# Squares of the last tile added on VectorE, one token sum on TensorE, and modulation parts placed 5, 2, 1 at four changes of stage

## The diff under test

VectorE now adds the square of the last tile to `sq_acc` as well, and TensorE makes one sum over the partitions, from `sq_acc`, in place of two. At the four turns (into the short convolution, the second and third feed-forward layers and the attention) five parts stand ahead of the sum, two between the sum and the spread, and one behind the spread; before it was the first sum, four parts, the second sum, two, the spread, two. The context tokens' squares ahead of the first feed-forward layer are summed in the same way.

```diff
-LATE_TURNS = {("ffn", 0): (0, 0, 4, None), ("sc", 0): (4, 2, 2, None), ("ffn", 1): (4, 2, 2, 8), ("ffn", 2): (4, 2, 2, None),
-              ("mla", 0): (4, 2, 2, 9)}
+LATE_TURNS = {("ffn", 0): (0, 0, 4, None), ("sc", 0): (5, 2, 1, None), ("ffn", 1): (5, 2, 1, 8), ("ffn", 2): (5, 2, 1, None),
+              ("mla", 0): (5, 2, 1, 9)}
...
-    def norm_sum(pe, m, width, last_tile):
-
-        pe.wait_ge(sq_ready, 2 * SQ_ROUND[m] + last_tile + 1)
-        last = sum_tokens(nt[:, 1, :] if last_tile else sq_acc, 0, width // P, not last_tile, last_tile == 1)
-        if last_tile:
-            last.then_inc(sum_ready, 1)
+    def norm_sum(pe, m, width):
+
+        pe.wait_ge(sq_ready, SQ_ROUND[m] + 1)
+        sum_tokens(sq_acc, 0, width // P, True, True).then_inc(sum_ready, 1)
...
-        if summed:
-            norm_sum(pe, m, width, 0)
         late_parts(pe, parts[0])
...
         if summed:
             keep_busy_until(pe, idle[0], GROUPS_BEFORE[key])
-            norm_sum(pe, m, width, 1)
+            norm_sum(pe, m, width)
         late_parts(pe, parts[1])
...
-        square = nc.vector.tensor_tensor(nt[:, k % 2, s_], h[:, k, s_], h[:, k, s_], ALU.mult)
+        step(nc.vector.tensor_tensor(nt[:, k % 2, s_], h[:, k, s_], h[:, k, s_], ALU.mult))
+        ins = nc.vector.tensor_tensor(sq_acc[:, s_], sq_acc[:, s_], nt[:, k % 2, s_], ALU.add)
         if k == KT - 1:
-            square.then_inc(sq_ready, 1)
-            return
-        step(square)
-        ins = nc.vector.tensor_tensor(sq_acc[:, s_], sq_acc[:, s_], nt[:, k % 2, s_], ALU.add)
-        if k == KT - 2:
             ins.then_inc(sq_ready, 1)
         else:
             step(ins)
...
-        pe.wait_ge(sq_ready, 2)
+        pe.wait_ge(sq_ready, 1)
         sum_tokens(sq_acc[:, L:T], 2, 2)
-        sum_tokens(nt[:, 1, L:T], 2, 2)
```

More of the change, by code:

```diff
@@ L856, in dve_square @@
             step(ins)
-    SQUARE_STEPS = 2 * (KT - 2)
+    SQUARE_STEPS = 2 * (KT - 1)
     SQ_ROUND = {}
```

## What the kernel has to compute

```python
def rms_norm(x, g):
    xf = x.astype(jnp.float32)
    y = xf * lax.rsqrt(jnp.mean(xf * xf, axis=-1, keepdims=True) + EPS)
    return (y * g.astype(jnp.float32)).astype(x.dtype)

def adaln_chunks(cond, w_mod, b_mod):
    m = jax.nn.silu(cond) @ w_mod + b_mod
    return jnp.split(m[:, None, :], N_MOD, axis=-1)

def pre(h, g, shift, scale):
    return rms_norm(h, g) * (1 + scale) + shift

def swiglu(h, w1, w3, w2):
    return (jax.nn.silu(h @ w1) * (h @ w3)) @ w2
...
        h_x = h_x + 0.5 * mx[2] * ffn1(pre(h_x, g_norm[i, 0], mx[0], mx[1]))
        nx = pre(h_x, g_norm[i, 1], mx[3], mx[4])
```

## Baseline

| what | value |
|---|---|
| time, median of 3 runs | 2280.69 us (2280.24 to 2281.05) |
| the profiled execution's own time | 2278.36 us |
| its span | 2276.2 us |
| granted TensorE clock, mean | 0.995 |
| TensorE busy | 2209.8 us (97%) |
| GpSimd busy | 1013.2 us (45%) |
| VectorE busy | 841.8 us (37%) |
| ScalarE busy | 792.9 us (35%) |

### Its profile

How to read it: one execution, slowest core, us unless ns; L and a number is a source line. 1 busy time by engine, 2 the same in 40 slices (tenths; PEclk the granted TensorE clock), 3 DMA queues, 4 the chain that set the end, 5 groups by cost and what they waited for, 6 DMA issues and landing times.

```text
span 2276.2 us, 37013 instructions
## 1 busy us (share of the span) xinstructions
PE 2209.8 (97%) x14686; PEld 1796.9 (79%) x14686; DVE 841.8 (37%) x1519; ACT 792.9 (35%) x1264; POOL 1013.2 (45%) x469
## 2 busy tenths in 40 slices
PE   6999999989999999999999999999999999899999
PEld 5789867778778888878878888887888887658999
DVE  4566556565511311344471131133122114662212
ACT  3445434433432132232233222223222222555443
POOL 0357622344344444434444444443444443305888
PEclk9999999999999999999999999999999999999999
DMA  8235476355443223325325323332433324304556
GB/s 284 93 103 158 134 265 218 142 200 187 175 150 118 93 93 94 99 76 175 94 70 168 104 93 93 94 97 80 171 94 93 93 93 133 105 19 122 185 185 185
DMA packets 90930, 297.55 MB, mean 131 GB/s; under 512 B 8992, under 2 KB 21664, under 8 KB 90400
## 3 DMA queue, kind: packets, MB, share of 16 engines
q1 hardware_dynamic: 90640, 295.05, 39.7%
q10 hardware_dynamic: 144, 0.34, 0.1%
HBM read 294.31 MB, written 1.05 MB: 130 GB/s over the span
## 4 chain that ended last, share of the span: by engine, by line
issue 55%; POOL 23%; PE 16%; DVE 2%; DMA 1%; ACT 1%; SPq 1%; POOLq 1%; DVEq 0%; ACTq 0%
POOL w_lo L575 23%; PE bank L603 3%; PE bank L607 3%; PE bank L604 3%; PE bank L647 2%; PE bank L1642 1%; PE bank L1653 1%; DVE gdn_outer L2012 1%; PE bank L1621 1%; PE bank L1095 1%; PE bank L1558 1%; DMA first_mods<-in_modstream 1%; DMA mod_raw<-in_modstream 0%; DVE gdn_outer L2014 0%; PE bank L1665 0%
## 5 line engine op out<-in xcount | busy, mean ns | idle before, releaser
L575 POOL TENSOR_TENSOR w_lo<-w_raw,w_hi 128x1024 fp32r<-128x1024 f32 x379 | 922.6, 2438 | 1083.6 <-ACT w_hi L867 1083.2
L603 PE MATMUL bank<-n_hi,w_lo 128*128 128x512 f32 (+1 forms) x2216 | 789.2, 356 | 9.0 <-POOL w_lo L575 5.5
L607 PE MATMUL bank<-n_lo,w_hi 128*128 128x512 f32 (+1 forms) x2216 | 781.8, 353 | 1.5 <-DVE n_lo L778 1.3
L604 PE MATMUL bank<-n_hi,w_hi 128*128 128x512 f32 (+1 forms) x2216 | 781.0, 352 | 0.0
L867 ACT CAST w_hi<-w_raw 128x1024 fp32r<-128x1024 f32 x383 | 401.2, 1049 | 757.8 <-PE bank L607 732.5
L603 PEld LDWEIGHTS bank<-n_hi,w_lo 128*128 128x128 f32 x2216 | 415.9, 188 | 87.2 <-issue 14.3
L607 PEld LDWEIGHTS bank<-n_lo,w_hi 128*128 128x128 f32 x2216 | 415.9, 188 | 67.9 <-DVE n_lo L778 2.5
L604 PEld LDWEIGHTS bank<-n_hi,w_hi 128*128 128x128 f32 x2216 | 416.1, 188 | 62.9
L2409 DVE TENSOR_TENSOR prod<-silu,bank 128x512 f32<-128x512 f32 (+1 forms) x88 | 54.7, 622 | 717.3 <-PE bank L607 710.1
L603 PE MATMUL bank<-g_hi,w_lo 128*128 128x512 f32 (+1 forms) x768 | 283.3, 369 | 2.1 <-DVE g_lo L2400 2.1
L607 PE MATMUL bank<-g_lo,w_hi 128*128 128x512 f32 (+1 forms) x768 | 283.3, 369 | 0.0
(11 more groups left out here) (385 smaller groups left out, 1878.8 us busy)
## 6 DMA issues: line engine op xcount, KB each, us to landing
w_raw<-in_stream SPq DMA_DIRECT2D x383, 512.0 KB, 3.6
late<-in_modstream SPq DMA_DIRECT2D x56, 512.0 KB, 4.5
mod_raw<-in_modstream SPq DMA_DIRECT2D x48, 512.0 KB, 6.0
w_raw<-in_modstream SPq DMA_DIRECT2D x48, 512.0 KB, 6.1
first_mods<-in_modstream SPq DMA_DIRECT2D x6, 1024.0 KB, 11.0
h<-in_tokens SPq DMA_DIRECT2D x2, 1024.0 KB, 6.3
first_mods<-in_modstream SPq DMA_DIRECT2D x4, 512.0 KB, 8.2
consts<-in_consts SPq DMA_DIRECT2D x1, 1152.0 KB, 5.8
```

The source lines that it names most:

```text
L575: nc.gpsimd.tensor_tensor(w_lo[:, slot, :], w_raw[:, slot, :], w_hi[:, slot, :].bitcast(F32), ALU.subtract).then_inc(w_lo_ready, 1)
L603: nc.tensor.matmul(out_ap, wl, hi, start=start, stop=False)
L604: nc.tensor.matmul(out_ap, wh, hi, start=False, stop=False)
L607: return nc.tensor.matmul(out_ap, wh, lo, start=False, stop=stop)
```

## Measured

New time over old: 1.0054, so slower.

The changed kernel took 2293.62 us (median of 7 runs, 2287.21 to 2297.37) against 2281.05 us for the kernel before (7 runs, 2276.91 to 2281.92). The ratio is 1.0054, with a 95% interval of 1.0041 to 1.0067: 12.3 us more (0.0054 x 2281), between 9.4 and 15.3.

What follows compares the result with a forecast made beforehand. TensorE sets the time except in a short chain between stages, from residual to first normalised tile. Four turns, each 2.0 us later, add about 8 us: 2280.7 + 8 = 2288.7 us, range 2285.8 to 2292.0.

Steps and rivals of the forecast that it cites:

- The one term of the sum: At the four turns, the second sum starts 2.0 us later (987.6 instead of 985.6), about 8 us in all.
- one that it put at nothing: Stage ahead of the first feed-forward layer: loses a few small sums off the chain, counted as nothing.
- The add of the last square: On VectorE at the turns, the 128x512 add runs against GpSimd's split and takes 2.77 us, against 0.69 us without it.
- Each turn would cost 2.0 us, the four about 8: Turn into the short convolution: sum at 987.6 instead of 985.6; the other three turns have the same rows.
- The strongest way to the other side: At the turns, add precedes split, takes 0.69 us; kernel about 2280.0, at best 2279; within 0.2% 0.10, faster 0.04.
- the 0.1 us: At the turns, if the add precedes the split and ends at 985.4, the sums start 0.1 us earlier.

## Afterwards

### Why the prediction was right in its main mechanism and too small in its sum

The prediction was 2288.7 us, 2285.8 to 2292.0, slower with a chance of 0.86, from a cost of 8 us. The kernel took 2293.62 us, which is slower, but above the range: the change cost 12.3 us. The one term of the sum came out; what failed is a term that it left out and one that it put at nothing.

- The add of the last square would start under GpSimd's weight split and take 2.77 us, where it takes 0.69 alone. Right, and this is the main cause of the measured outcome. In the changed kernel the add took 2.72 us and ended 0.55 us behind the split, and TensorE's sum waited 1.84 to 1.91 us for it at each of four turns. With ScalarE's work held back so that the split started behind the add, the same add took 0.69 us, and the kernel fell from 1.0054 to 1.0018 of the time before. The Trainium skill has this rule on its page "SBUF — State Buffer", in the section "Who interferes with whom": a VectorE instruction with two inputs in SBUF contends with a GpSimd instruction that reads SBUF, and the one that starts second stands still until the first is done. The trace agrees with the 2.72 us against 0.69, and with an end 0.55 us behind the split's.
- Each turn would cost 2.0 us, the four about 8. Right for the wait alone. The gap at a turn runs from the start of a stage's last product to the start of the next stage's first, and was 7.3 us before. At the three turns of the changed kernel with a full clock it was 9.24 to 9.31 us, 1.94 to 2.00 more. With TensorE kept busy by needless products through the wait, the four gaps came to 36.8 us against 29.2, 7.6 us more, or 1.9 us each.
- TensorE's clock stands nowhere in the prediction, and the sum had no term for it. This is the first step that failed. TensorE is now idle for 1.84 us or more at a turn, where it was working before. In the trace of the changed kernel it was granted 0.86 of its clock over the 12 us of one turn, and the gap there was 10.46 us in place of 9.2 to 9.3. With only the turns changed it was 0.86 and 0.72 at two turns, with gaps of 10.59 and 12.14 us. With two needless products in the wait it was 1.00 at all four. The page "TensorE: Matmul & The Clock Gate" of the Trainium skill, in Part 1, says that an engine without work is put at 1.2 GHz and gets 2.4 GHz back by working; the lower grants at the turns came behind the new idle time. They are not tied to it alone: in the stage ahead of the first feed-forward layer the kernel before has them too (0.89 over 30.40 us; 0.79 over 32.50 us in the changed kernel). The kernel with the filled wait stood about 3 us under the changed one, by their ratios to the kernel before, whose intervals overlap. In the two traces with unfilled waits at all four turns the lower clock lengthened the gaps by 1.2 and by 4.2 us, 2.7 on average. So the traces show that the clock falls, and its mean cost, some 3 us, is only estimated.
- The stage ahead of the first feed-forward layer was counted as nothing. This is the second step that failed. I read it on TensorE, as a few small sums less, and did not read it on VectorE, where the same helper now makes one more add in front of the residual that frees TensorE's banks. In the changed kernel TensorE waited 3.30 us there (0.71 before), and in all four kernels with this add 3.30 to 5.93 us, against 0.69 and 0.71 in the two without it. With this part of the change alone TensorE waited 5.78 us and the kernel took 1.8 us more (1.0008, interval 0.9999 to 1.0018). The delay on the two engines is shown; its price in the time is too small for these runs to tell from nothing, but there was no ground for a zero.
- The strongest way to the other side was that the add gets in ahead of the split and costs nothing. It did not, at any of the four turns that were read in the changed kernel. The split's start hangs on the same last product as the square does: at the first turn it came 0.22 us behind the square's start, as before (0.21). Nor would the 0.1 us have been gained that the prediction saw there: with the split held back the sum started 3.03 us behind the stage's last product, and 2.96 us before, as the five parts ahead of it took 2.7 us.

The wait in the four turns (7.6 us) and the context add (1.8 us) make 9.4, which is what the kernel with the filled wait measured (9.4 us more than before). The rest to 12.3, 2.9 us, is near the 2.7 that the lower clock put into the gaps of two traces. What stays open is how the part of the 12.3 us beyond the wait divides between the clock and the stage ahead of the first feed-forward layer, as both vary from one execution to the next and that stage has a lower clock of its own.

### What to carry to other kernels

An instruction's cost is that of the place where it will stand: look for the same instruction in the trace with the other engines doing what they will do there, and take that row, even if the usual one is a quarter of it. Then ask who waits for it: the held add cost 2 us at each of four turns and nothing at the three points where no engine needed its result. When a new wait falls on TensorE, allow in the range for a lower clock behind it, as it came at some of the turns here and not at others. And where a helper is changed, read every place that calls it, on each engine that its work stands on.

### What the runs showed that I had not expected

- Idle time of 1.84 to 1.91 us on TensorE ahead of the sum was followed by a lower granted clock at one of four turns in one trace and at two of four in another, and at none of the four where the wait was filled with products. The extra time in the gap was 1.2, 1.3 and 2.9 us. The turns hit were not the same in the two traces. Even behind a filled wait the clock fell once, in the stage that follows the fourth turn (0.79 over 1944.00 to 1952.00).
- Whether a short VectorE instruction or a GpSimd split comes first is worth 2 us for a difference of a few tenths. In the out stage a square that started 0.18 us ahead of the split took 0.42 us (580.55 against 580.73, kernel before), and one that started 0.34 us behind it took 2.45 us (581.61 against 581.27, changed kernel).
